# Decoder layer on eight cores: key scratch as two planes of whole rows, query transfers as flat rows

**Profiler page.** One profiled execution on the slowest core, in us unless ns is written; L12 is line 12 of the kernel. 1 busy time (PEld: TensorE's weight loads), 2 busy tenths in 40 slices (PEclk: granted clock), 3 DMA queues, 4 the chain that ended last, 5 costly groups with the idle time before them and its releaser, 6 DMA issues.

```text
span 821.5 us, 10909 instructions; the slowest of 8 cores (803.1 to 821.5 us)
## 1 busy us (share of the span) xinstructions
PE 773.3 (94%) x4278; PEld 673.2 (82%) x4278; DVE 396.0 (48%) x524; ACT 325.2 (40%) x565; POOL 115.4 (14%) x111
## 2 busy tenths in 40 slices
PE   5999999999999999999979999896897999999995
PEld 3878888888888888888869889685777999999995
DVE  4786786354522000200036977785655554545543
ACT  5644454211211111311135566675654444435441
POOL 1333520022000000000025555000010000000000
PEclk9998887888999999999989999998998999999998
DMA  5635368723425211139954577677361556565511
GB/s 186 194 125 207 118 202 245 194 87 128 179 103 205 89 51 40 52 107 244 262 162 103 130 189 151 149 145 237 107 228 57 200 181 204 162 205 172 192 66 51
DMA packets 62705, 125.51 MB, mean 153 GB/s; under 512 B 5280, under 2 KB 24224, under 8 KB 62528
## 3 DMA queue, kind: packets, MB, share of 16 engines
q1 hardware_dynamic: 54544, 104.48, 43.9%
q10 hardware_dynamic: 8016, 20.21, 6.5%
q0 software_dynamic: 96, 0.14, 0.1%
HBM read 96.35 MB, written 28.46 MB: 152 GB/s over the span
## 4 chain that ended last, share of the span: by engine, by line
PE 73%; DVE 8%; DMA 7%; issue 5%; ACT 3%; POOL 2%; SPq 1%; ACTq 0%; DVEq 0%; POOLq 0%
PE wide L668 15%; PE turn L703 11%; PE out L703 10%; PE wide L1365 8%; PE turn L1530 8%; PE out L1530 8%; PE out L668 5%; PE out L997 3%; PE wide L950 3%; DMA a_k<-k_scratch 3%; DVE a_product L1116 2%; DMA p_wraw<-in_w_qk 1%; PE turn L982 1%; DMA p_xraw<-in_x_all 1%; POOL a_attn L1218 1%
## 5 line engine op out<-in xcount | busy, mean ns | idle before, releaser
L668 PE MATMUL wide<-p_hhi,p_whi 128*128 128x512 f32 x192 | 83.7, 436 | 12.2 <-DVE p_wlo L517 8.8
L1395 DVE TENSOR_TENSOR f_wlo<-f_wraw,f_whi 128x1024 fp32r<-128x1024 f32 x66 | 77.3, 1221 | 11.2 <-ACT f_whi L1391 11.2
L668 PE MATMUL wide<-p_hhi,p_wlo 128*128 128x512 f32 x192 | 81.2, 423 | 0.0
L668 PE MATMUL wide<-p_hlo,p_whi 128*128 128x512 f32 x192 | 81.0, 422 | 0.0
L1218 POOL TENSOR_TENSOR a_attn<-a_product 128x1024 f32<-128x1024 f32 x24 | 45.4, 1890 | 254.1 <-DVE a_product L1116 252.5
L997 PEld LDWEIGHTS out<-a_v,a_attnt 128*128 128x128 f32 x576 | 71.5, 196 | 9.3 <-issue 6.1
L997 PE MATMUL out<-a_v,a_attnt 128*128 128x64 f32 (+1 forms) x576 | 70.6, 277 | 4.7 <-ACT a_attnt L1046 2.7
L950 PE MATMUL wide<-a_k,a_q 128*128 128x512 f32 x192 | 59.8, 441 | 14.9 <-issue 5.6
L1391 ACT ACTIVATE f_whi<-f_wraw 128x1024 fp32r<-128x1024 f32 x66 | 66.7, 1050 | 0.0
L668 PEld LDWEIGHTS wide<-p_hhi,p_whi 128*128 128x128 f32 x192 | 40.4, 210 | 23.0 <-DVE p_wlo L517 8.4
L950 PEld LDWEIGHTS wide<-a_k,a_q 128*128 128x128 f32 x192 | 35.6, 204 | 24.5 <-issue 19.1
(11 more groups left out here) (176 smaller groups left out, 1730.2 us busy)
## 6 DMA issues: line engine op xcount, KB each, us to landing
k_scratch<-p_out ACTq DMA_DIRECT2D x32, 512.0 KB, 3.2
a_k<-k_scratch SPq DMA_DIRECT2D x32, 512.0 KB
f_wraw<-in_w_gate SPq DMA_DIRECT2D x22, 512.0 KB, 3.3
f_wraw<-in_w_up SPq DMA_DIRECT2D x22, 512.0 KB, 4.6
f_wraw<-in_w_down SPq DMA_DIRECT2D x22, 512.0 KB, 4.8
p_wraw<-in_w_qk SPq DMA_DIRECT2D x36, 256.0 KB, 5.2
p_xraw<-in_x_all SPq DMA_DIRECT2D x16, 512.0 KB, 3.8
v_scratch<-p_vout SPq DMA_DIRECT2D x32, 256.0 KB, 2.0
```

The source lines that it names most:

```text
L668: mm = pe.matmul(bank[o % BANKS][:, 0:w], w_part[s][:, c, :], h_part[:, c, :], start=(c == 0 and i == 0), stop=(c == KC - 1 and i == 2))
L1395: dve.tensor_tensor(w_lo[q % RING][:], w_raw[q % RING][:], w_hi[q % RING][:].bitcast(F32), ALU.subtract).then_inc(S["w_lo"], 1)
```

**Old kernel.**

| | before |
|---|---|
| time, median of 3 runs | 817.46 us (815.98 to 837.04) |
| profiled execution, its own time | 823.47 us |
| profiled execution, span of the slowest core | 821.5 us (cores: 803.1 to 821.5) |
| PE busy | 773.3 us (94%) |
| PEld / DVE / ACT / POOL busy | 673.2 / 396.0 / 325.2 / 115.4 us |
| data moved | 125.51 MB in 62705 packets, mean 153 GB/s |
| queue of SyncE (q1) | 54544 packets, 104.48 MB, 43.9% of 16 engines |
| queue of ScalarE (q10) | 8016 packets, 20.21 MB, 6.5% of 16 engines |

**Computes.**

```python
def reference(x, positions, ...):            # x: 1 x 2048 x 1024, float32
    h = rmsnorm(x, norm_attn_g)
    proj = h @ w_in                          # q, k, v of both groups
    dq, dk = partial_rope(dq), partial_rope(dk)      # 4 heads x 2 maps x 64
    d_out = differential_attention(dq, dk, dv, lam)  # (softmax1 - lam * softmax2) @ V
    s_out = stick_breaking_attention(sq, sk, sv)     # 8 heads x 64
    x = x + concat(rmsnorm(d_out), rmsnorm(s_out)) @ w_out
    x = x + (silu(h2 @ w_gate) * (h2 @ w_up)) @ w_down   # h2 = rmsnorm(x)
    return rmsnorm(x)
```

**Modification.** The key scratch was one array: feature row, block of 512 tokens, part (high or low), token. It becomes two planes, one for each part, each of feature rows of 2048 tokens (8 KB). A store, which had 4 KB in a row of device memory, now has 2 KB in each of two planes; a key load, which had 2 KB pieces, now has 8 KB rows. The four key transfers of a group are issued map by map and no longer part by part. The query loads describe their rows of 2 parts x 256 tokens as one flat row of 2 KB on both sides.

```diff
-            dst = C["q_scr"][rows, :, :] if b is None else C["k_scr"][rows, b, :, :]
+            dst = C["q_scr"][rows, :, :] if b is None else C["k_scr"][:, rows, b * BLK:(b + 1) * BLK].rearrange("i r t -> r i t")
...
-    def maps_of(scratch, g, m):
+    def map_rows(scratch, g, m):
 
         if g < STICKS:
-            return scratch[g * COLS + m * HEAD_DIM:g * COLS + (m + 1) * HEAD_DIM]
-        turned = scratch[STICKS * COLS:PAIRS * COLS]
-        return turned.rearrange("(f m j) a b c -> f m j a b c" if len(turned.shape) == 4 else "(f m j) a b -> f m j a b", f=ROT, m=2 * STICKS)[:, 2 * (g - STICKS) + m]
+            return scratch[g * COLS + m * HEAD_DIM:g * COLS + (m + 1) * HEAD_DIM, :]
+        return scratch[STICKS * COLS:PAIRS * COLS, :].rearrange("(f m j) t -> f m j t", f=ROT, m=2 * STICKS)[:, 2 * (g - STICKS) + m]
...
-        for i in range(2):
-            for m in range(2):
-                rows = maps_of(C["k_scr"], g, m)
-                sp.dma_start(k_st[g % K_RING][i * HEAD_DIM:(i + 1) * HEAD_DIM, m, :].bitcast(F32),
-                             rows[:, :, i, :] if g < STICKS else rows[:, :, :, i, :]).then_inc(k_loaded[g % K_RING], 16)
+        for m in range(2):
+            for i in range(2):
+                sp.dma_start(k_st[g % K_RING][i * HEAD_DIM:(i + 1) * HEAD_DIM, m, :].bitcast(F32), map_rows(C["k_scr"][i], g, m))\
+                  .then_inc(k_loaded[g % K_RING], 16)
...
-                sp.dma_start(q_st[g % Q_RING][half * HEAD_DIM:(half + 1) * HEAD_DIM, m, :, :].bitcast(F32), maps_of(C["q_scr"], g, m))\
-                  .then_inc(q_loaded[g % Q_RING], 16)
+                sp.dma_start(q_st[g % Q_RING][half * HEAD_DIM:(half + 1) * HEAD_DIM, m, :, :].rearrange("r l t -> r (l t)").bitcast(F32),
+                             map_rows(C["q_scr"].rearrange("r l t -> r (l t)"), g, m)).then_inc(q_loaded[g % Q_RING], 16)
...
-                 k_scr=nc.dram_tensor("k_scratch", [PAIRS * COLS, BLOCKS, 2, BLK], F32).ap(),
+                 k_scr=nc.dram_tensor("k_scratch", [2, PAIRS * COLS, SEQ], F32).ap(),
```

**After the run.** Change in run time: +0.82%.

| | before | after the change |
|---|---|---|
| time, median of 17 runs each, taken side by side | 819.59 us | 825.65 us |
| ratio to before, 95% interval | | 1.0082 (1.0060 to 1.0103) |
| profiled execution, span of the slowest core | 821.5 us | 818.8 us |
| key stores on that core, from issue to landing, median (longest) | 3.2 us (7.6) | 5.8 us (13.4) |
| share of 16 engines used by ScalarE's queue | 6.5% | 12.5% |

The kernel became 0.8% slower. 811 us (802 to 820) had been predicted, with a gain of 0.8%. The ratio leaves out runs in which a whole die ran at a lower clock; the two profiled spans are one execution each and stand the other way round, so the traces are used for mechanisms and the ratios for the verdict.

A forecast was written before the change was run, and what follows sets the result against it. TensorE was taken to bound the kernel nearly everywhere except the end of attention; 4 to 5 us less idle and some 2 us of slow clock gave 6 to 7 us less, 811 us, range 802 to 820 us.

The forecast's parts named there:

- the end of attention is the one place where the layout of the keys sets the end: End of attention: the last group's keys, requested late, hold up scores until 560.8 us; first groups' keys come over 30 us early.
- the stores stay hidden: Key stores: rows shrink from 4 KB to 2 KB; landing in 3.2 us, one per 6 us or so, even twice fits.
- the last load of the keys falls from 20.8 to 15 to 17 us: End of attention: 8 KB rows instead of 2 KB pieces mean fewer packets, so the load takes 15 to 17 us.
- the half-used engines: Last key load: 2 MB at about 100 GB/s, DMA share 0.60, seemingly occupying about half of the engines.
- the kernel gains 6 to 7 us through the loads: End of attention: a shorter last key load removes TensorE idle time and slow clock, 6 to 7 us in sum.
- 4 to 5 us of TensorE's idle time: In 550 to 560 us: the shorter last key load removes 4 to 5 us of TensorE's 5 us idle.
- 2 us of its slow clock behind it: The 10 us after the idle: granted clock 0.67 cost about 3 us, of which some 2 us come back.
- The strongest way to the other side: Last key load: spread over fewer DMA engines, it doubles to 42 us, kernel about 838 us; slower by over 2%: 0.09.

**Why the prediction was wrong.**

**The cause of the outcome.** The kernel is 0.8% slower because its key stores became slow, and they became slow because of where their 2 KB pieces lie: in two planes whose rows begin 8 KB apart. With the stores alone in the new pattern the kernel took 1.4% more (1.0138, 1.0109 to 1.0168). With the changed kernel's rows padded to 10 KB, so with the same number and size of packets, the store landed in 3.1 us at the median where it had taken 5.8 (3.2 before), and the kernel took 0.9% less than before (0.9914, 0.9889 to 0.9939).

**How it reached the end of the kernel.** A staging tile is filled again when its store has landed, and there are two. In the projection the median landing went from 3.2 to 5.8 us, and in 100 to 150 us to 9 or 10 us for stores on the chain, with the DMA share at 1.00 and only 174 GB/s moved. ScalarE's waits for a tile rose from 7.9 to 26.0 us per core. ScalarE also splits the weights and activations into high and low parts for TensorE, so its delay passed on: TensorE stood idle for a mean of 6.8 of the 50 us in that stretch, against 3.7 us before and 4.2 us with rows padded to 10 KB, and for 10.2 us on the slowest core. The weight loads that share the DMA engines landed a little later too (a mean over the cores of 5.2 us after 4.7, in 50 to 230 us), but ScalarE did not wait longer for them (7.4 us per core after, 9.1 before).

**That the end of attention is the one place where the layout of the keys sets the end**: wrong, by looking at loads alone. The layout also sets the pace of the projection, through the stores.

**That the stores stay hidden, since they land in 3.2 us, one is issued per 6 us or so, and even twice the landing would fit**: this is the step that failed. The size was nearly right, 1.8 times and not twice. But stores are not issued evenly: on the timeline of before they start at 97.5, 100.5 and 104.8 us, and at 117.9, 120.9 and 123.9 us, 3 to 4 us apart. With two tiles and such bunches 3.2 us fit and 5.8 us do not, and in a bunch two slow stores share the engines and take 9 to 10 us each. A mean spacing hid the bursts. The smaller piece was the wrong thing to look at, too: at the other pitch, pieces of 2 KB landed as fast as pieces of 4 KB (2.7 and 2.6 us at the shortest).

**That the last load of the keys falls from 20.8 to 15 to 17 us**: wrong. From the issue of its last transfer to the landing it took 20.7 and 20.0 us after the change and 20.9 and 19.0 us with the stores put back, where it stood on the chain, and 18.8 to 21.3 us before. Fewer and longer packets did not shorten it. Nor is 20.8 us the time of the whole 2 MB: the issue of its four transfers began 4.3 us earlier on the core with the 20.8 us. The DMA share over the load hardly moved either, 0.71 before and 0.66 after (20 us each, on core 2), and before it stood at 0.4 to 0.6 in 28 of 40 slices of half a microsecond. While the first four groups' keys load it is about 1 (1.06 in 380 to 390 us before, 1.00 after), so the last load seems to use some half of the engines before and after. The Trainium skill, "DMA: Bandwidth & Descriptors", section "Why a DMA increments its semaphore by 16 and not by 1", says that the number of engines is the largest up to 16 that divides the size of the slowest dimension on both sides. By that rule these loads, with a slowest dimension of 8 (`f`) before and after, get 8 engines of 16, and the first four groups, with 64 rows, get 16; the trace agrees with its shares of 0.5 and 1, though no run here changed that dimension. The prediction had seen the half-used engines, and put the gain in the wrong factor.

**That the kernel gains 6 to 7 us through the loads, 4 to 5 us of TensorE's idle time and 2 us of its slow clock behind it**: the sign and roughly the size were right for the loads taken alone, 0.6% or some 5 us (0.9940, 0.9901 to 0.9979), but not through a shorter load, and that is luck. What fell is the issue on SyncE's queue, from 5.7 to 7.9 us to 2.4 to 3.3 us for four query loads behind four key loads. Whether that, the order map by map or something else makes the 0.6% is open. Flat query rows alone gave 1.0000 (0.9951 to 1.0048) and left the issue long. TensorE's wait for the keys does not settle it: per core it was 4.6 us before and 1.7 us with the stores put back, but also 1.8 us with the flat query rows alone, which gained nothing, so it differs between executions by more than the effect. What the clock gave back was not separated.

**The strongest way to the other side**, a pattern that spreads over fewer engines and doubles the last load, did not happen: it took 20.0 and 20.7 us. The range of 802 to 820 us missed 825.65 us; it had no term for the stores at all.

**What stays open.** With the high and low rows side by side in one array, the same 2 KB pieces 8 KB apart, the stores landed in 4.1 us and gave a ratio of 1.0012 (0.9978 to 1.0046), between the two. Why 8 KB apart in two distant planes costs more than 8 KB apart in one array was not separated. A pitch that is a power of two is not enough to make a store slow: before, pieces of 4 KB lay 16 KB apart and landed in 3.2 us. That the two pieces of a feature lie exactly 8 MB apart is not it: one unused row between the planes left the landing at 5.4 us and the ratio at 1.0064 (1.0006 to 1.0122). The padding to 10 KB also moved the planes from 8 to 10 MB apart, and no run did that alone. Why a pitch of 8 KB is slow was not measured either. The Trainium skill, "DMA: Bandwidth & Descriptors", section "Latency and other measured facts", reports copies between device-memory tensors that slow down at large power-of-two row pitches (207 GB/s at 512 KiB, 103 at 4 MiB) and get their rate back with 4 KiB of padding, and calls aliasing of memory channels an inference. The pitch here is far smaller, and the runs agree on the padding: 2 KB of it took the median landing from 5.8 to 3.1 us.

**What to carry to other kernels.**

When a scratch is laid out anew for its reader, work out the writer's pattern as well: the rows between its pieces, not only their size, and try a pitch that is not a power of two before giving the layout up. Judge whether a transfer stays hidden by the closest pair of its issues in the timeline and by how many buffers wait on it, not by its mean spacing. And when a transfer keeps only half of the DMA engines busy, do not count on longer rows: here they left it as long as it was.

**What the runs showed of the hardware.**

- 256 pieces of 2 KB stored from 128 partitions landed at the shortest in 3.6 us with rows 8 KB apart in two planes, 3.0 us with all pieces 8 KB apart in one array, 2.7 us with rows 10 KB apart; 128 pieces of 4 KB at a pitch of 16 KB took 2.6 us.
- With all eight cores storing, the pitch of 8 KB raised the engine time of a megabyte on the stores' queue in 50 to 230 us from 44 us (share times 16 engines times 180 us, over the megabytes; mean of the cores) to 65 us. With 10 KB it was 44 us, in as many packets.
- The last of the four transfers of a key load of 2 MB landed 20.85 us after its issue in rows of 8 KB and 20.79 us after it in pieces of 2 KB.
- The time that a queue's issues take seems to depend on what was issued ahead: four flat query loads took 5.3 to 7.5 us to issue behind key loads of 1024 pieces of 2 KB, and 2.4 to 3.3 us behind key loads of 256 rows of 8 KB, the stores being the same.
